# Reordering the work of five engine queues in a two-layer hybrid decoder step on eight cores

## The chip, the cores and the metric

The kernel runs on the eight cores of one Trainium2 chip. Each core computes one prompt sequence of the batch and one eighth of the sample group, with no traffic between cores. The metric is device time in microseconds (us) of the slowest core. The trace is one profiled execution, read on its slowest core (core 2).

## The reference

The program is one inference step of a decoder trunk of two layers. Two groups share the weights: prompts (8 sequences of 2048 tokens, no state) and samples (128 sequences of 4 tokens, with conv states and a cached memory of 256 tokens). The model width is 1024. Per layer:

```
h = rmsnorm(x); z = h @ w_in      # a_val a_gate | gb gc hb | uv | xd | gates 4 x 1024
A: silu(layernorm(conv31(a_val * sigmoid(a_gate)))) @ w_a_out
B: (gb * conv3(gc * hb)) @ w_b_out
C: u, v = gelu(uv); (u * (W_s layernorm(v) + b), chunks of 128) @ w_c_out
D: ((trailing means over 2/4/8/16 of xd) - xd, per group w_d_grp) * scale_d @ w_d_out
x += (sum_i sigmoid(gate_i) * y_i) @ w_mix_out
x += softmax(rmsnorm(x) w_q . mem_k / 16) mem_v @ w_xo       # 4 heads, 256 memory tokens
a, b = conv3(rmsnorm(x) @ w_up)   # 2 x 2816 channels
x += (silu(a) * b) @ w_down
```

After the second layer comes a final RMSNorm. The outputs are both groups' activations, the new conv, pool and FFN states, the last chunk's v rows and the prompt's memory keys and values. Matmul operands are bf16, sums fp32.

## The kernel before

**Tiling and stages.** Channels lie on the partitions, tokens on the free axis. A core's 2048 prompt tokens are worked in four passes, `PASSES`: pass i is layer i // 2, half i % 2, with 1024 tokens in two tiles A and B of 512. The core's 16 sample sequences (64 tokens) ride along: their mixer block and queries in the passes of the first half (0 and 2, `s_mix`), their attention output and FFN in those of the second (1 and 3, `s_ffn`). The sample group's key products (`pe_qk_s`, 16 units `ck`) are computed from the cached keys in passes 0 and 2, spread over the up and down stages; the value products (`pe_av_s`) in passes 1 and 3. Each pass runs mixers, merge, attention, up, down (`pe_program`, L919).

**Order.** Each engine has one queue, written out by hand in a function of its own per stage: `pe_*` (TensorE), `act_*` (ScalarE), `dve_*` (VectorE), `pool_*` (GpSimd), `sp_*` (SyncE). A queue never reorders; engines meet through counting semaphores (`q.wait_ge(*act.at("sq", ...))` waits until ScalarE's operation of that name is done).

**PSUM** is four slots of 128 x 1024 fp32, dealt round robin: `take` (L337) gives a product the next slot and waits until the product that had it four takes earlier has been read out by ScalarE and VectorE. Each `take` in TensorE's order, small or large, moves the round on by one.

**Weights** come as units of 512 KB (128 x 2048 bf16) into nine SBUF slots, in the order that `unit_rows` (L1955) writes out. GpSimd issues each load in `pool_unit` (L2009); a load first waits until TensorE has marked the unit that held the slot, nine units earlier, as released (`pe.mark("unit", ...)`). In the same queue stand two GpSimd computations: the builder of diagonal conv weights (L2016) and the product silu(a) * b of each of 22 FFN channel groups (`pool_fin`, L2024).

**The mixers.** `pe_mixers` (L799), `act_mixers` (L1228) and `dve_mixers` (L1775) hold the hand-made interleaving of the two tiles. The norm's squares of a tile (`act_sq`, written over HB) feed a sum over the channels by matmuls with ones (`pe_ms`), its inverse root (`act_stat`), then eight products x * g * r on VectorE (`dve_hb`). `act_sig` is the sigmoid of branch A's gate, `dve_glu` its product, `dve_d` the trailing means of branch D, `pe_ln` and `act_lnstat` a layer norm over channels with the suffix a or c, `pe_tr` transposes the normed v of branch C, `pe_sp` applies the position mixer, `pe_cv` are the input projections of B and C, `pe_wdg` the grouped map of D. Conv B reads diagonal weights that ScalarE scales (L1089).

**The merge.** Eight output blocks o of 128 channels; for each, the four branches i in order 0 to 3 (A, B, C, D): a gate product (16 matmuls of 128 x 512) in one slot and the branch's output product (8) in another; ScalarE takes the sigmoid, VectorE multiplies and adds. In sample passes `pe_merge_s` (L563) follows each block with all four branches of the samples in one slot, and there the gate units (each two blocks wide) and branch units are released, at odd o.

**Attention, up, down.** `pe_attention` (L863): per tile and 128-token block, scores, exp, probability, transposition, value product and output projection. `pe_up` (L723): 22 channel groups j, halves a = 0 and 1, a slot for each (j, a) with both tiles; ScalarE's centre tap (L1187) and two more taps by VectorE (L1719) drain it. A unit index u covers j = 2u and 2u + 1, and in sample passes one key product follows each u; the other five stand in the down stage:

```
DN_QK = ((11,), (12, 13), (14,), (15,))
```

`pe_down` (L775) takes a slot for A and one for B, then multiplies k = 0 to 19 of both tiles, then k = 20, 21. `dve_down` (L1757) adds the results to x and interleaves the eight norm products of the next pass's tile A.

## Time and profile before

| what | us |
|---|---|
| median of 3 runs | 3114.03 |
| lowest, highest | 3110.14, 3114.13 |
| the profiled execution | 3111.72 |
| its span on core 2 | 3110.2 |
| spans of the eight cores | 3085.9 to 3110.2 |
| mean granted TensorE clock | 0.962 to 0.967 |
| TensorE busy | 2793.0 (90%) |
| VectorE, ScalarE, GpSimd busy | 1558.6, 1157.0, 478.5 |

The span runs from the first to the last instruction of the core; the execution's own time is 1.5 us more. Engines are named PE (TensorE matmul), PEld (its weight load), DVE (VectorE), ACT (ScalarE), POOL (GpSimd), SP (SyncE). A granted clock of 1.00 is 2.4 GHz. A bracket behind a row of a timeline, as in [3.37 <-DVE ARENA L1695], is the engine's idle time ahead of that row and what ended it. A waits row is headed by the waiting instruction and, behind the arrow, the engine, tile and line that released it.

### The profile page before, as it was taken

How to read it: one execution, taken by the hardware profiler on the slowest of the kernel's cores; microseconds unless marked ns; L12 is line 12 of the kernel's file. 1: busy time of each engine (PE TensorE's matmuls, PEld its weight loads, DVE VectorE, ACT ScalarE, POOL GpSimd, SP SyncE). 2: the span in 40 equal slices, each digit the busy share in tenths (PEclk: the TensorE clock that was granted, in tenths of full speed). 3: DMA queues.
4: the chain of work that ended last, by engine and by line, in shares of the span. 5: the costliest groups of instructions: out<-in, count | busy, mean ns of one | idle time of the engine just before them, and what ended most of it. 6: DMA issues, size and time to landing. Idle time of an engine off the chain costs nothing.

```text
span 3110.2 us, 45394 instructions; the slowest of 8 cores (3085.9 to 3110.2 us)
## 1 busy us (share of the span) xinstructions
PE 2793.0 (90%) x17311; PEld 1349.4 (43%) x17584; DVE 1558.6 (50%) x2057; ACT 1157.0 (37%) x1857; POOL 478.5 (15%) x547
## 2 busy tenths in 40 slices
PE   3889999899899999899987999988998899988998
PEld 1444444344344444444443444443443444444444
DVE  3553335564265444678245533455624554356862
ACT  2552225343055213456135411243414632243541
POOL 2000010143110011033110001002420100111330
PEclk9999999999899999999998999999999999999999
DMA  7634363365844456434555435434566445553432
GB/s 173 136 55 84 65 119 62 68 105 98 190 97 95 79 94 122 75 63 71 142 127 115 78 65 119 89 64 78 104 118 168 88 78 105 105 109 54 76 67 77
DMA packets 113044, 301.44 MB, mean 97 GB/s; under 512 B 12672, under 2 KB 37632, under 8 KB 112768
## 3 DMA queue, kind: packets, MB, share of 16 engines
q0 software_dynamic: 63056, 226.85, 41.5%
q1 hardware_dynamic: 49776, 71.68, 8.4%
q8 instruction: 144, 2.36, 0.3%
q14 instruction: 68, 0.56, 0.1%
HBM read 477.55 MB, written 27.87 MB: 163 GB/s over the span
## 4 chain that ended last, share of the span: by engine, by line
PE 74%; DVE 9%; issue 6%; ACT 6%; DMA 3%; POOL 1%; DVEq 0%; ACTq 0%; SPq 0%; POOLq 0%
PE PSA L349 59%; PE PSA L750 10%; PE PSA L421 2%; DVE FT L1719 2%; DMA WS<-w_in 2%; PE PSA L482 2%; DVE ARENA L1545 1%; DVE HB L1443 1%; PE PSA L719 1%; ACT FT L1187 1%; POOL ARENA L2027 1%; ACT HB L951 1%; DMA PP<-pp 1%; DVE ARENA L1695 1%; DMA WS<-w_down 0%
## 5 line engine op out<-in xcount | busy, mean ns | idle before, releaser
L349 PE MATMUL PSA<-HB,WS 128*128 128x512 bf16 x6788 | 1549.5, 383 | 78.4 <-DVE FT L1719 41.4
L349 PEld LDWEIGHTS PSA<-HB,WS 128*128 128x128 bf16 x6976 | 678.6, 99 | 897.6 <-issue 126.9
L349 PE MATMUL PSA<-ARENA,WS 128*128 128x512 bf16 x2144 | 513.3, 390 | 53.2 <-DVE ARENA L1695 19.2
L1719 DVE SCALAR_TENSOR_TENSOR FT<-PSA,PP,FT 128x1023 f32<-128x1023 f32 (+1 forms) x352 | 433.2, 1277 | 179.0 <-ACT HF L1191 175.9
L349 PEld LDWEIGHTS PSA<-ARENA,WS 128*128 128x128 bf16 x2176 | 214.8, 100 | 317.7 <-issue 81.9
L750 PE MATMUL PSA<-ARENA,WS 128*128 128x512 bf16 x1374 | 313.5, 388 | 24.1 <-DVE FT L1719 12.4
L1120 ACT ACTIVATE FT<-PSA 128x1024 f32<-128x1024 f32 x128 | 131.1, 1024 | 508.9 <-PE PSA L349 508.8
L1187 ACT ACTIVATE FT<-PSA,PP 128x1024 f32<-128x1024 f32 x176 | 210.5, 1205 | 283.1 <-POOL ARENA L2027 158.3
L1629 DVE TENSOR_TENSOR FT<-PSA,FT 128x1024 f32<-128x1024 f32 x96 | 117.6, 1225 | 300.4 <-PE PSA L349 300.4
L2027 POOL TENSOR_TENSOR ARENA<-FT 128x1024 bf16<-128x1024 f32 x88 | 208.0, 2364 | 277.0 <-ACT FT L1200 271.7
L750 PEld LDWEIGHTS PSA<-ARENA,WS 128*128 128x128 bf16 x1408 | 139.1, 100 | 192.1 <-issue 36.4
L951 ACT ACTIVATE HB<-XT 128x1024 bf16<-128x1024 f32 x104 | 107.6, 1054 | 294.9 <-DVE XT L1656 155.3
L1443 DVE SCALAR_TENSOR_TENSOR HB<-XT,PP,STAT 128x512 bf16<-128x512 f32 x192 | 134.3, 765 | 146.6 <-ACT STAT L960 137.3
L1656 DVE TENSOR_TENSOR XT<-XT,PSA 128x1024 f32<-128x1024 f32 x80 | 97.6, 1220 | 178.7 <-PE PSA L349 122.9
L2022 POOL DMA_DIRECT2D WS<-w_in x128 | 69.2, 545 | 600.2 <-PE PSA L349 368.2
L349 PE MATMUL PSA<-HB,ONES 128*128 128x512 bf16 x217 | 60.2, 422 | 64.4 <-ACT HB L951 63.9
L1656 DVE TENSOR_TENSOR FT<-XT,PSA 128x1024 f32<-128x1024 f32 x16 | 19.5, 1222 | 186.0 <-PE PSA L750 186.0
L1629 DVE TENSOR_TENSOR CU<-PSA,FT 128x1024 f32<-128x1024 f32 x32 | 39.2, 1225 | 138.5 <-PE PSA L349 127.8
L2022 POOL DMA_DIRECT2D WS<-w_up x88 | 47.5, 545 | 320.0 <-PE PSA L349 320.0
L1200 ACT ACTIVATE FT<-FT 128x1024 f32<-128x1024 f32 x88 | 94.0, 1068 | 3.6 <-DVE FT L1719 3.6
L2022 POOL DMA_DIRECT2D WS<-w_br x32 | 17.2, 539 | 442.1 <-PE PSA L349 442.1
L1632 DVE TENSOR_TENSOR CU<-CU,FT 128x1024 f32<-128x1024 f32 x64 | 78.5, 1226 | 6.7
...
## 6 DMA issues: line engine op xcount, KB each, us to landing
WS<-w_in POOLq DMA_DIRECT2D x128, 512.0 KB, 9.4
...
```

What stands on the lines that cost most here:

```text
L349: ins = q.e.matmul(out, lhs, rhs, start=(i == 0), stop=(i == len(terms) - 1))
L750: ins = q.e.matmul(out, w[k // 8](k % 8), src(k), start=(k == 0), stop=(k == 21))
L951: q.e.activation(HB[:, 2 * u:2 * u + 2, t.cols], src, AF.Square).then_inc(*act.inc("sq", nm, p.i, t.name, u))
L1120: q.e.activation(fw(i), of("mg", p.i, o, i), AF.Sigmoid).then_inc(*act.inc("ps", "mg", p.i, o, i))
L1187: q.e.activation(fw(r), of("up", p.i, j, a), AF.Identity, bias=ppc(l, "ffn_conv_b", jc), scale=ppc(l, "ffn_conv_w", jc * 3 + 2)) \
L1200: q.e.activation(fw(2 * j % 4), fw(2 * j % 4), AF.Silu).then_inc(*act.inc("silu", p.i, j))
L1443: q.e.scalar_tensor_tensor(out=HB[:, c, t.cols], in0=XT[:, c, t.cols], scalar=ppc(p.l, gname, c), in1=STAT[:, t.cols], op0=ALU.mult, op1=A ...
L1629: q.e.tensor_tensor(out=acc if i == 0 else gs, in0=of("my", p.i, o, i), in1=gs, op=ALU.mult).then_inc(*dve.inc("ps", "my", p.i, o, i))
L1656: q.e.tensor_tensor(out=out, in0=x, in1=two(of(stage, p.i, t.name, u)), op=ALU.add).then_inc(*dve.inc("ps", stage, p.i, t.name, u))
L1719: q.e.scalar_tensor_tensor(out=fw(r)[:, s:GW], in0=of("up", p.i, j, a)[:, 0:GW - s], scalar=ppc(l, "ffn_conv_w", jc * 3 + k), in1=fw(r)[:, ...
L2022: q.e.dma_start(out=tile[:, 0:width], in_=src).then_inc(filled, 16)
L2027: q.e.tensor_tensor(out=FIN[:, j, :], in0=fw(2 * j % 4), in1=fw((2 * j + 1) % 4), op=ALU.mult).then_inc(*pool.inc("fin", p.i, j))
```

## The change

No product of the prompt group is added or removed; the order of the queues changes, and the grouping of some small ones.

- Merge: the branches are worked in the order `BRANCHES = (2, 3, 0, 1)`, each waiting for its own input. The sample gates and outputs of a branch are computed at odd o for both blocks of its units, right behind that branch's prompt products, with a slot each, and the units are released there.
- Key products: all 16 in the up stage, two behind each of the units u = 0 to 4, one behind 5 to 10. Their weight units move with them.
- Up: the sum of B's squares takes its slot ahead of the first three groups; for j = 0 the taps go (1,0), (0,0), (1,1), (0,1).
- Down: B's slot is taken behind A's first 40 matmuls. VectorE's norm products 2 to 7 of the next pass go behind the residual of B's last piece.
- Mixers: transposes and u product of A ahead of A's layer norm a, the position mixer of A behind the B-branch products, the layer norm c of B behind it. ScalarE squares B and the samples ahead of A's second sigmoid (in pass 3 behind it); VectorE splits the trailing means of A around the two gated products.
- Attention: scores, transpositions and value products in another order on three engines; two of four output copies of B go from VectorE to ScalarE.
- Program start: ScalarE no longer waits for parameters and constants ahead of its first squares; SyncE loads the parameters after two of the four quarters of x.

```diff
+BRANCHES = (2, 3, 0, 1)
...
-DN_QK = ((11,), (12, 13), (14,), (15,))
+UP_QK = [(2 * u, 2 * u + 1) if u < 5 else (5 + u,) for u in range(11)]
...
+        def y_ready(q, p, i, name):
+            q.wait_ge(*(act if i in (0, 3) else dve).at("yin", i, p.i, name))
+
...
-                for i in range(4):
+                for i in BRANCHES:
...
+                        y_ready(q, p, i, t.name)
...
+                    if p.s_mix and o % 2 == 1:
+                        pe_merge_s(q, p, o, i)
                 if p.s_mix:
-                    pe_merge_s(q, p, o)
...
+        def pe_merge_s(q, p, o, i):
+
+            y_ready(q, p, i, "S")
+            d = take(q, "mS", p.i, o, i)
+            for h in range(2):
+                w = wcol(("in", p.i, 16 + 4 * i + o // 2), h)
+                mms(q, PSA[:, d + h * NST:d + (h + 1) * NST], [(w(k), HS[:, k, :]) for k in range(8)])
+            for h in range(2):
+                w = branch_col(p, i, o - 1 + h)
+                ins = mms(q, PSA[:, d + 512 + h * NST:d + 512 + (h + 1) * NST], [(w(k), YS[:, i, k, :]) for k in range(4)])
+            ins.then_inc(*pe.inc("mS", p.i, o, i))
+            pe.mark("unit", "in", p.i, 16 + 4 * i + o // 2)
+            pe.mark("unit", "br", p.i, o // 2, i // 2)
...
+            q.wait_ge(*dve.at("ps", "o", p.i, t.name, 3 if t is TA else 2))
+            if t is TB:
+                q.wait_ge(*act.at("ps", "o", p.i, "B", 3))
...
         def pe_up(q, p):
             first = [(0, 0), (0, 1), (1, 0)]
+            ms = take(q, "ms", "n3", p.i, "B")
             at = [take(q, "up", p.i, j, a) for j, a in first]
             groups = [(j, a, d) for (j, a), d in zip(first, at)]
             up_first(q, p, groups[:2], TA)
-            pe_ms(q, p, "n3", TB)
+            pe_ms(q, p, "n3", TB, ms)
             up_first(q, p, groups[2:], TA)
             up_first(q, p, groups, TB)
             for u in range(11):
...
                 if p.s_mix:
-                    pe_qk_s(q, p, u)
+                    for si in UP_QK[u]:
+                        pe_qk_s(q, p, si)
...
-            if p.s_mix:
-                for si in DN_QK[o2]:
-                    pe_qk_s(q, p, si)
...
-            at = [take(q, "dn", p.i, t.name, 0) for t in (TA, TB)]
+            at = {}
...
-                for t, d in zip((TA, TB), at):
+                for t in (TA, TB):
+                    if k0 == 0:
+                        at[t] = take(q, "dn", p.i, t.name, 0)
...
             pe_a(q, p, TB, 1)
+            pe_tr(q, p, TA)
+            pe_cv(q, p, TA, 10, "cu")
             pe_ln(q, p, "a", TA)
             if p.s_mix:
                 pe_conv_s(q, p)
             pe_cv(q, p, TB, 12, "cv")
-            pe_cv(q, p, TA, 10, "cu")
-            pe_ln(q, p, "c", TB)
+            pe_sp(q, p, TA)
             if p.s_mix:
                 zs(q, p, ("cu", p.i, "S"), [win(p, 10 + c // 2, c % 2) for c in range(4)], "n1")
                 pe_sp_s(q, p)
-            pe_tr(q, p, TA)
-            pe_sp(q, p, TA)
+            pe_ln(q, p, "c", TB)
             pe_cv(q, p, TB, 10, "cu")
...
             for u in range(4):
                 pe_q(q, p, TB, u)
-                pe_scores(q, p, TA, u)
-                if p.s_ffn:
+                for b in ((0,), (1, 2), (3,), ())[u]:
+                    pe_scores(q, p, TA, b)
+                if p.s_ffn and u < 2:
                     pe_av_s(q, p, 12 + u)
-            if p.s_mix:
-                q.wait_ge(*dve.at("hb", "n2", p.i, "S", 7))
-                proj_s(q, p, ("q", p.i, "S"), "wq", lambda k: HS[:, k, :])
             pe_pt(q, p, TA, 0)
             pe_scores(q, p, TB, 0)
             pe_pt(q, p, TA, 1)
+            if p.s_mix:
+                q.wait_ge(*dve.at("hb", "n2", p.i, "S", 7))
+                proj_s(q, p, ("q", p.i, "S"), "wq", lambda k: HS[:, k, :])
+            if p.s_ffn:
+                pe_av_s(q, p, 14)
+                pe_av_s(q, p, 15)
+            for h in range(4):
+                pe_av(q, p, TA, h)
             pe_scores(q, p, TB, 1)
-            pe_av(q, p, TA, 0)
-            pe_av(q, p, TA, 1)
             pe_scores(q, p, TB, 2)
-            pe_av(q, p, TA, 2)
-            pe_av(q, p, TA, 3)
+            pe_xo(q, p, TA, 0)
             pe_scores(q, p, TB, 3)
-            pe_xo(q, p, TA, 0)
+            pe_xo(q, p, TA, 1)
             pe_pt(q, p, TB, 0)
-            pe_xo(q, p, TA, 1)
             pe_xo(q, p, TA, 2)
             pe_pt(q, p, TB, 1)
             pe_xo(q, p, TA, 3)
...
+        def act_o(q, p, t, h):
+            q.wait_ge(*pe.at("o", p.i, t.name, h))
+            q.e.copy(O[:, 2 * h:2 * h + 2, t.cols], two(of("o", p.i, t.name, h))).then_inc(*act.inc("ps", "o", p.i, t.name, h))
...
             act_sig(q, p, TA, 0)
-            act_sig(q, p, TA, 1)
+            if p.s_mix:
+                act_sq_s(q, p, "n1")
+            if last:
+                act_sig(q, p, TA, 1)
             for u in range(4):
                 act_sq(q, p, "n1", TB, u)
             if not last:
+                act_sig(q, p, TA, 1)
                 act_stat(q, p, "n1", TB)
             if p.s_mix:
-                act_sq_s(q, p, "n1")
                 act_stat_s(q, p, "n1")
...
             act_sig(q, p, TB, 1)
+            act_tr(q, p, TA)
+            act_gelu(q, p, TA, "cu", 0)
+            act_gelu(q, p, TA, "cu", 1)
             act_lnstat(q, p, "a", TA)
             if p.s_mix:
                 act_conv_s(q, p)
             act_cv(q, p, TB)
-            act_gelu(q, p, TA, "cu", 0)
-            act_gelu(q, p, TA, "cu", 1)
-            act_lnstat(q, p, "c", TB)
...
-            act_tr(q, p, TA)
+            act_lnstat(q, p, "c", TB)
             act_vn(q, p, TB)
             act_gelu(q, p, TB, "cu", 0)
             act_gelu(q, p, TB, "cu", 1)
...
-                act_exp(q, p, TA, u)
-                if p.s_ffn:
+                for b in ((0,), (1, 2), (3,), ())[u]:
+                    act_exp(q, p, TA, b)
+                if p.s_ffn and u < 2:
                     act_av_s(q, p, 12 + u)
+            act_pt(q, p, TA, 0)
+            act_pt(q, p, TA, 1)
...
-            act_exp(q, p, TB, 0)
-            act_pt(q, p, TA, 1)
+            if p.s_ffn:
+                act_av_s(q, p, 14)
+                act_av_s(q, p, 15)
             act_exp(q, p, TB, 1)
             act_exp(q, p, TB, 2)
             act_exp(q, p, TB, 3)
+            act_sq(q, p, "n3", TA, 0)
             act_pt(q, p, TB, 0)
-            act_sq(q, p, "n3", TA, 0)
             act_sq(q, p, "n3", TA, 1)
             act_pt(q, p, TB, 1)
             act_sq(q, p, "n3", TA, 2)
+            act_o(q, p, TB, 1)
+            act_o(q, p, TB, 3)
             act_sq(q, p, "n3", TA, 3)
...
-            q.wait_ge(cst_in, 16)
-            q.wait_ge(*dve.at("const"))
...
+        def dve_d(q, p, t, cs=(0, 1, 2, 3)):
...
+            if cs[0] == 0:
...
+            for c in cs:
...
-                for k in (1, 0):
-                    for a in range(2):
...
+                for k, a in ((1, 0), (0, 0), (1, 1), (0, 1)) if j == 0 else ((1, 0), (1, 1), (0, 0), (0, 1)):
...
+                    q.wait_ge(*act.at("ps", "up", p.i, j, a))
+                    q.wait_ge(*dve.back(1 if j == 0 else 2))
...
             dve_dn_s(q, p, 2)
             if p.i + 1 < len(PASSES):
-                dve_hb(q, PASSES[p.i + 1], "n1", TA, "g_mix")
+                dve_hb(q, PASSES[p.i + 1], "n1", TA, "g_mix", 0, 2)
             dve_res(q, p, "dn", TB, 3)
             dve_dn_s(q, p, 3)
+            if p.i + 1 < len(PASSES):
+                dve_hb(q, PASSES[p.i + 1], "n1", TA, "g_mix", 2, 8)
 
         def dve_mixers(q, p):
             l, last = p.l, PASSES[p.i - 1] if p.i == 3 else None
...
-            dve_d(q, p, TA)
-            dve_glu(q, p, TA, 0)
-            dve_glu(q, p, TA, 1)
+            if last:
+                dve_glu(q, p, TA, 0)
+                dve_d(q, p, TA, (0, 1))
+                dve_glu(q, p, TA, 1)
+                dve_d(q, p, TA, (2, 3))
+            else:
+                dve_d(q, p, TA, (0, 1, 2))
+                dve_glu(q, p, TA, 0)
...
                 dve_lncast_s(q, p, "a")
             dve_lncast(q, p, "c", TB)
+            dve_sp(q, p, TA)
             dve_ln(q, p, "c", TB)
...
-            dve_prob(q, p, TA, 3)
+            dve_o(q, p, TA, 0)
+            dve_o(q, p, TA, 1)
+            dve_o(q, p, TA, 2)
+            dve_o(q, p, TA, 3)
             dve_max(q, p, TB, 1)
             dve_prob(q, p, TB, 0)
-            dve_o(q, p, TA, 0)
-            dve_o(q, p, TA, 1)
             dve_max(q, p, TB, 2)
             dve_prob(q, p, TB, 1)
-            dve_o(q, p, TA, 2)
-            dve_o(q, p, TA, 3)
             dve_max(q, p, TB, 3)
             dve_prob(q, p, TB, 2)
             dve_res(q, p, "xo", TA, 0)
             dve_prob(q, p, TB, 3)
             for u in range(1, 4):
                 dve_res(q, p, "xo", TA, u)
-            for h in range(4):
-                dve_o(q, p, TB, h)
+            dve_o(q, p, TB, 0)
+            dve_o(q, p, TB, 2)
             if p.s_ffn:
                 dve_res_s(q, p, "xo")
             dve_res(q, p, "xo", TB, 0)
...
                     if o % 2 == 0:
-                        for i in range(4):
+                        for n, i in enumerate(BRANCHES):
                             win_rows(16 + 4 * i + o // 2)
-                            if i % 2 == 0:
+                            if n % 2 == 0:
                                 row(("br", p.i, o // 2, i // 2), w_br[l, i // 2, o // 2])
...
                 for o2 in range(4):
                     for part in range(3):
                         kc = min(8, 22 - 8 * part)
                         row(("dn", p.i, o2, part), w_down[l, o2][:, 2048 * part:2048 * part + 256 * kc], 256 * kc)
-                    if p.s_mix:
...
             q = Queue(e)
-            for u in range(4):
-                sp_x(q, PASSES[0], TA, u)
+            sp_x(q, PASSES[0], TA, 0)
+            sp_x(q, PASSES[0], TA, 1)
             q.e.dma_start(out=PPt[:], in_=pp_d).then_inc(cst_in, 16)
+            sp_x(q, PASSES[0], TA, 2)
+            sp_x(q, PASSES[0], TA, 3)
             q.e.dma_start(out=XS[:], in_=xsT).then_inc(xs_in, 16)
```

## Rows read from the trace of the kernel before

**Rows 1.** The page, engines: busy us, share of the span, instructions.

```profile
PE 2793.0 (90%) x17311; PEld 1349.4 (43%) x17584; DVE 1558.6 (50%) x2057; ACT 1157.0 (37%) x1857; POOL 478.5 (15%) x547
```

**Rows 2.** TensorE's waits in the whole span: us in total, times, longest.

```profile
PE PSA L349 <- ACT HB L951: 63.9, 6, 26.9
PE PSA L349 <- DVE FT L1719: 41.4, 26, 4.9
PE PSA L456 <- ACT ARENA L1050: 22.3, 4, 6.0
...
PE PSA L349 <- DMA WS<-w_br: 15.7, 6, 4.7
...
PE PSA L750 <- DVE FT L1719: 12.4, 3, 4.5
...
PE PSA L349 <- ACT HS L969: 9.1, 3, 3.5
...
PE PSA L750 <- DMA WS<-w_down: 6.1, 1, 6.1
...
PE PSA L349 <- DMA WS<-w_in: 5.0, 5, 1.8
...
PE PSA L349 <- DMA WS<-w_mix_out: 3.6, 3, 1.7
PE PSA L750 <- ACT CUS L1224: 3.5, 1, 3.5
```

**Rows 3.** Timeline, TensorE, attention of pass 0: start, us, what, idle before.

```profile
526.52 5.30 PE L349 MATMUL PSA<-ARENA,WS 128*128 128x512 bf16 x16 [3.37 <-DVE ARENA L1695]
```

**Rows 4.** Timeline, TensorE and VectorE, one unit of the up stage, pass 0.

```profile
610.27 0.54 PE L349 MATMUL PSA<-QS,WS 128*128 128x4 bf16 x16
610.68 3.61 PE L349 MATMUL PSA<-HB,WS 128*128 128x512 bf16 x16
614.68 5.56 PE L349 MATMUL PSA<-HB,WS 128*128 128x512 bf16 x24 [0.40 <-DVE FT L1719]
...
611.96 3.66 DVE L1719 SCALAR_TENSOR_TENSOR FT<-PSA,PP,FT 128x1023 f32<-128x1023 f32 x3 [0.70 <-ACT HF L1191]
```

**Rows 5.** Timeline, ScalarE at program start; TensorE at starts of passes 0 and 3.

```profile
21.53 1.28 ACT L951 ACT_TABLE_LOAD   x1 [21.53 <-DMA PP<-pp]
...
69.86 3.52 PE L349 MATMUL PSA<-HB,ONES 128*128 128x512 bf16 x8 [14.76 <-ACT HB L951]
...
2399.57 3.57 PE L349 MATMUL PSA<-HB,ONES 128*128 128x512 bf16 x8 [7.98 <-ACT HB L951]
```

**Rows 6.** Timeline, TensorE and ScalarE, mixers of pass 0.

```profile
129.08 3.57 PE L349 MATMUL PSA<-SQ,ONES 128*128 128x512 bf16 x8 [7.61 <-DVE SQ L1465]
...
165.62 4.74 PE L349 MATMUL PSA<-HB,WS 128*128 128x512 bf16 x14 [5.60 <-DVE YS L1840]
...
175.05 4.73 ACT L1089 ACTIVATE ARENA<-PSA,PP 128x512 bf16<-128x512 f32 x8
```

**Rows 7.** Windows: us, busy PE PEld DVE ACT POOL, clock, DMA share, GB/s.

```profile
508.00:557.00 49.00, 38.95 (x280) 21.13 (x283) 28.97 (x30) 22.14 (x54) 3.72 (x7) 0.93 0.36 65
1244.00:1292.00 48.00, 39.47 (x296) 21.89 (x298) 29.67 (x31) 21.78 (x54) 4.25 (x8) 0.89 0.42 78
574.00:599.00 25.00, 15.26 (x68) 5.82 (x69) 15.19 (x17) 7.17 (x10) 3.41 (x3) 0.86 0.23 43
...
614.68:743.80 129.12, 125.11 (x691) 57.82 (x704) 86.73 (x79) 60.48 (x88) 54.04 (x43) 1.00 0.62 105
```

**Rows 8.** Timeline, TensorE, VectorE, GpSimd, turns to pass 1 and pass 2.

```profile
847.38 8.86 PE L421 MATMUL PSA<-HB,WS 128*128 128x512 bf16 x31 [8.51 <-DVE SCS L1699]
...
836.54 8.97 DVE L1443 SCALAR_TENSOR_TENSOR HB<-XT,PP,STAT 128x512 bf16<-128x512 f32 x8 [8.24 <-ACT STAT L960]
1566.61 5.39 DVE L1443 SCALAR_TENSOR_TENSOR HB<-XT,PP,STAT 128x512 bf16<-128x512 f32 x8 [8.87 <-ACT STAT L960]
...
840.63 3.67 POOL L2016 TENSOR_TENSOR WS<-ID,PP 128x2048 bf16<-128x2048 f32 x1
```

147 lines of the change are left out of this document (61 added, 86 removed).

## The prediction

> **What bounds the kernel now.** I read the page first: TensorE is busy for 2793.0 of 3110.2 us [rows 1]. The change removes no large product, so it can only win what TensorE stands still (some 295 us over the trace's gaps, which modelled matmul ends blur) and the time at the lower of the granted clock's two levels, 1.2 instead of 2.4 GHz. Second comes the list of TensorE's waits [rows 2]: no single cause owns the idle time; it is a hundred waits of 1 to 8 us on VectorE (FT), ScalarE (HB, ARENA) and weight loads. Third, the timelines at these places, because a wait costs twice: before 526.52 TensorE stood for 3.37 us, and the 16 matmuls behind it took 5.30 us [rows 3]; 16 such matmuls behind no gap take 3.61 [rows 4]. So a gap of this kind costs 1.7 us on top; I call that one slow stretch. Last, windows tell how full the engines and DMA are.
>
> **The change part by part.** Terms are us saved of the profiled execution, 3111.72 us (span 3110.2).
>
> *Start of the program: 3.5.* ScalarE waits for the parameter load until 21.53, loads its table (1.28) and only then squares [rows 5]; TensorE's first sum starts at 26.9 (the longest HB wait) [rows 2]. In the new order it squares each quarter of x as it lands, only the last quarter being behind the parameter load in SyncE's queue. Left are one square (a fourth of the 4 us between 22.8 and 26.9) and a hand-over behind about 21.5 to 22: 23.4. The parameters' other readers come later than that. Bounds 0 to 5.
>
> *Sum of tile B's squares at each pass start: 44.5.* The squares stand in ScalarE's queue behind the second sigmoid of A, which waits for VectorE's gated product, which stands behind all of A's pools. The four waits run from 14.76 (pass 0) to 7.98 (pass 3) [rows 5], together 35.5 of the HB row's 63.9, which holds the 26.9 too; the sample sum waits 3.5 in passes 0 and 2, 6.9 of the HS row's 9.1 [rows 2]. The eight matmuls of a sum show 3.5 us, half of a clean 16 is 1.8 [rows 4, 5]; slow stretches add 7.5 over the four passes. The change puts the squares ahead of that sigmoid (in pass 3, where ScalarE's norm of the last pass is in the way, the gated product goes ahead of the pools). In pass 0 I take 5.4 back: weights and tile B are still landing, and the next product needs the slot that the later sigmoid drains. 35.5 + 6.9 + 7.5 - 5.4 = 44.5. Bounds 25 (VectorE late for the next product by half of each wait) and 50.
>
> *Mixers up to conv B: 22.* In each sample pass (0 and 2) TensorE stands 7.61 for the squares of a layer norm [rows 6], about 5.6 for the transposed tile (the ARENA row has four) [rows 2] and 5.60 for the next product [rows 6], with two slow stretches: 22.2. Transposes, u product and position mixer of A move into these gaps. What comes in their place: the layer norm of C on B queues on VectorE behind the position mixer's two operations of 1.22 (3.66/3) [rows 4], with the hand-over 3.1; conv B starts when ScalarE has made the eight diagonals, which took 4.73 [rows 6]; one slow stretch. 22.2 - 3.1 - 4.7 - 1.7 = 12.7, taken as 13, twice. Passes 1 and 3 have no sample work to fill with. Their wait of some 5.5 goes, but conv B hangs on ScalarE, which comes to the diagonals 2 us later than now behind the moved layer norm: -2 each. 26 - 4 = 22; bounds 0 and 45.
>
> *Merge of the sample passes: 30.* A gate unit is held until all four branches have been read for the samples at the end of an odd output block; load n waits for the release of unit n-9. TensorE waits 15.7 for w_br, 5.0 for w_in, 3.6 for w_mix_out [rows 2]. Released branch by branch, the loads are spread. The sample gates become 16 pieces a pass with the same matmuls; each takes a slot and a small operation of ScalarE and one or two of VectorE, beside which both have time (1.2 us each per branch, against TensorE's 5). 24.3 and four slow stretches at the longer waits, rounded to 30; if the pieces' slots are late half the time it is 12. Bounds 12 and 32. Branches C and D first, B and A last: nothing, as TensorE stands there for weights alone.
>
> *Attention: 31.* In its middle TensorE is idle for 49.00 - 38.95 = 10.1 us in pass 0 and 48.00 - 39.47 = 8.5 in pass 1, at clocks of 0.93 and 0.89 [rows 7]. With two slow stretches each: 13.5 and 11.9. Scores move ahead, A's value products come behind the copies, two of B's outputs go to ScalarE. Left are about 4.1 and 5.6 at the first output projection and the last scores, as the exp of B is now behind A's copies. 9.4 x 2 + 6.3 x 2 = 31; bounds 8 and 45.
>
> *Start of the up stage: 22.* TensorE stands for 9.7 of 25 us there in pass 0, clock 0.86 [rows 7]. Of the FT row's 41.4 [rows 2], 0.40 at each of 18 later units is 7.5; the other 34 are two waits in each pass, 8.8 in a sample pass and 8.2 in the others. In the new order B's sum takes its slot first and VectorE drains the first group with its second operation. New: 1.6 for the last residual of xo in sample passes, 1.0 for the sample sum in the others. Pass 0: 8.8 - 1.6 - 3.0 (the stall below, at the first unit) - 0.8 (the slower rate behind it) = 3.4. Pass 1: 8.2 - 1.0 + 0.3 = 7.5. Twice each: 22; bounds 8 and 32.
>
> *Body of the up stage: -37.* Sample passes now have two key products behind each of the first five units, where there was one. Each takes a slot, and slots go round by four. Behind one product, the second group of the next unit needs the slot of group (2u+1, 0); it starts at 614.68 after a wait of 0.40, 4.38 after the end (610.3) of the unit's last group: ScalarE's copy, then the second of VectorE's three operations from 611.96 [rows 4]. Behind two products it is the first group that needs this slot, 3.6 us earlier. The stall is 4.38 - 0.41 (the first product) - 0.40 (the old wait) - 0.54 (the second product, gone from the down stage) = 3.0. Four units: 12.1, and a slow stretch of 1.6 behind each, 6.4: 18.5 a pass, 37 for two. If VectorE's order lets it be hidden it is nothing; if each stall slows the whole unit it is 30 a pass. Bounds 0 and -60. Each moved key load is one more issue in GpSimd's queue ahead of its products; GpSimd is busy for 54.04 of 129.12 us [rows 7], so that is free.
>
> *Start of the down stage: 24.* TensorE takes two slots at once and stands for VectorE's and ScalarE's last reads: 12.4 and 3.5 in the two L750 rows, 15.9 [rows 2]. Now A's slot is enough and B's is taken behind 40 matmuls. With two slow stretches per pass, which begin after 4 us gaps, less what remains of them, 8: 24; bounds 14 and 26.
>
> *w_down in pass 0: 9.* One wait of 6.1 [rows 2] and about 3 of lower clock around it: two key units stood in the ring ahead of those weights. Bounds 3 and 9.
>
> *Turn of a pass: 6.5.* TensorE waits 8.51 at the first projection of pass 1, for VectorE's key sum behind eight norm products [rows 8]. The sum is gone from here; two of the products stay ahead of B's last residual, six go behind it. What then sets the start are these products: they took 8.97 here, with a GpSimd operation of 3.67 in their midst, and 5.39 at the next turn without one [rows 8]. I take 6 + 0 + 0.5; bounds 0 and 15. The overlap costs 3.6 by these rows. The Trainium skill, page "SBUF — State Buffer", section "SBUF: two separate sides", says that a GpSimd operation and a VectorE operation with two SBUF operands exclude each other for a whole instruction; by that rule, the trace agrees (8.97 against 5.39), and without it the sum would be 8.5 higher over the turns.
>
> Sum: 3.5 + 44.5 + 22 + 30 + 31 + 22 - 37 + 24 + 9 + 6.5 = 155.5. The profiled execution, 3111.72, becomes 2956.2; it is 2.3 under the median of the runs, 3114.03, so the median after is 2958.
>
> **The rivals.** *B: half of the soft gains is given back, 3005 (2985 to 3040).* TensorE runs out of each removed wait into the next, since VectorE and ScalarE have the same work in the same chain. For: VectorE is busy for 28.97 and ScalarE for 22.14 of 49 us in attention [rows 7]. Against: over a span VectorE is busy half of the time [rows 1]. Starts at 25, mixers at 8, attention at 18 take 19.5 + 14 + 13 = 46.5 off the sum: 3114 - 109 = 3005.
>
> *A: the up stall isn't there, 2921.* VectorE, idle for a third of the stage (86.73 of 129.12) [rows 7], might drain in time. Against: it can't begin on a group before TensorE ends it, so being ahead doesn't shorten the 4.38. 2958 - 37 = 2921.
>
> *D: the key loads decide, slower, 3136.* The first five units of up in sample passes now need four loads of 512 KB in 18 us where three came in 14.9 (four groups of 3.6 and a product). The DMA share there is 0.62 [rows 7]. If loads land one behind another at 9.5 us, a unit takes 38, 20 more in ten units, and w_down, 15, is late behind them: 3114 - 155.5 - 37 + 200 + 15 = 3136. It decides from 9.3 us a load, where they cost the 192.5 that all else saves. Against: three units in 14.9 us are 5.0 each at a share of 0.62, and four in 18.2 are 4.6 each.
>
> *E: the order doesn't matter, 3108 to 3120*: each wait moves to its neighbour, 3114.
>
> **How the numbers follow.** Forecast 0.55, B 0.28, A 0.10, D 0.04, E 0.03. The likeliest's own range is 2930 to 2985. The range of 8 in 10 takes in A's value and most of B: 2920 to 3030. A measurement of this kernel can tell 0.2%, 6 us, from no change. Faster: forecast, B and A, 0.93; same, 0.03, is E's; slower, 0.04, is D's.
>
> **What would show it.** Right: no waits over 1 us on w_br, w_in, w_mix_out and w_down; the HB row down to about 25; in the up stages of passes 0 and 2 four or five waits of about 3.3 on the taps, at a granted clock below today's 1.00 [rows 7], and none in passes 1 and 3; no wait over 1 us at the first matmul of down; conv B of passes 1 and 3 no earlier within its pass. Wrong: up stages as long as before (A); waits of 4 us and more on HB or YS in all four mixers (B); WS loads at the head of TensorE's waits (D).

## The result

The changed kernel takes 2980.3 us (2979.4 to 2980.5) where the kernel before took 3112.2 in the same session: a ratio of 0.9575, interval 0.9557 to 0.9594. The forecast was 2958 and the range 2920 to 3030, so the direction and the range held and the size was 22 us too good: the profiled execution saved 131 us (3111.7 to 2980.5), not 155.5. (Some executions of this program are disturbed and several per cent longer; all times below are medians of the others, and each ratio is taken to the kernel before on the same chip.)

The page's engines (of core 5, now the slowest):

```profile
PE 2788.7 (94%) x17584; PEld 1343.5 (45%) x17584; DVE 1548.8 (52%) x2041; ACT 1173.5 (39%) x1885; POOL 477.1 (16%) x547
```

The span and granted clock of two cores:

```profile
core 2: 2971.6 us, clock 0.974
...
core 5: 2979.0 us, clock 0.973
```

TensorE's busy time is nearly what it was [rows 1]; its idle time shrank and the clock rose from 0.963 to 0.974. TensorE's waits on core 2 (us in total, times, longest), which answer to [rows 2]:

```profile
PE PSA L351 <- DVE FT L1736: 45.6, 28, 3.7
PE PSA L351 <- ACT HB L954: 24.7, 3, 22.2
PE PSA L424 <- DVE HB L1461: 15.0, 6, 4.3
PE PSA L519 <- ACT ARENA L1009: 14.0, 4, 4.9
PE PSA L351 <- DVE HS L1467: 8.6, 1, 8.6
```

Gone from this core's list are w_br, w_in, w_mix_out and w_down and both L750 rows; of HB, 2.5 us are left beyond the 22.2 of the program start. FT, second before at 41.4, now leads, but it is another wait: not at the start of up and down, but once per unit in the up stages of passes 0 and 2. The wait of 8.6 for VectorE's HS is new, and so is L519 (the grouped map of D waits for ScalarE's GELU).

I split core 2 by the starts of its stages in the timeline of TensorE and set my terms beside the difference (us saved, passes 0 to 3; the five key products of 0.54, which moved from down to up, are counted where they stand):

```
                              measured                   sum    predicted
program start                 4.6                        4.6      3.5
pass start to A's conv       11.0  11.4  14.3   7.4     44.1     51.0 (44.5 + turns 6.5)
A's conv to B's conv         13.0  -3.0  13.0  -3.4     19.6     22
B's conv to merge            -2.0  -0.1  -0.6  -0.1     -2.8      0
merge                        16.8   0    13.9   0       30.7     30
attention                     9.8   5.5   9.8   5.4     30.5     31
up                          -20.4   6.9 -18.7   7.5    -24.7    -20.4 (22 - 37 - 5.4)
down                         17.4   5.2   8.4   5.4     36.4     38.4 (24 + 9 + 5.4)
core 2                                                 138.4    155.5
```

The time is 7.4 us worse than core 2 shows, as core 5 is now the slowest: before it was the fastest one, at 3085.9, and won 107 us where core 2 won 139. The mean of the eight spans went from 3099.2 to 2974.3, 125 us.

### The profile page after: what moved, and what is told of

It reads as the page before. It is cut to its first block, busy times and chain, and to the rows that moved or that the text cites. A ratio compares the mean times of both kernels' runs of the same rounds, so it can differ in the third digit from the quotient of the medians.

```text
span 2979.0 us, 45759 instructions; the slowest of 8 cores (2971.1 to 2979.0 us)
## 1 busy us (share of the span) xinstructions
PE 2788.7 (94%) x17584; PEld 1343.5 (45%) x17584; DVE 1548.8 (52%) x2041; ACT 1173.5 (39%) x1885; POOL 477.1 (16%) x547
## 4 chain that ended last, share of the span: by engine, by line
PE 81%; DVE 7%; issue 5%; ACT 5%; DMA 2%; SPq 0%; DVEq 0%; POOL 0%; ACTq 0%; POOLq 0%
PE PSA L351 65%; PE PSA L751 10%; DVE FT L1736 2%; PE PSA L485 2%; DVE HB L1461 2%; PE PSA L424 1%; PE PSA L718 1%; DMA ARENA<-wsS 1%; DMA XT<-xpT 1%; DVE ARENA L1563 1%; DVE XT L1673 0%; ACT L990 0%; ACT ARENA L1009 0%; ACT FT L1160 0%; ACT ARENA L1043 0%
## 5 line engine op out<-in xcount | busy, mean ns | idle before, releaser
L351 PE MATMUL PSA<-HB,WS 128*128 128x512 bf16 x6976 | 1570.0, 383 | 53.2 <-DVE FT L1736 39.2
L351 PE MATMUL PSA<-ARENA,WS 128*128 128x512 bf16 x2176 | 506.1, 383 | 19.4 <-ACT QS L1187 6.5
L751 PE MATMUL PSA<-ARENA,WS 128*128 128x512 bf16 x1408 | 306.3, 379 | 0.0
L1461 DVE SCALAR_TENSOR_TENSOR HB<-XT,PP,STAT 128x512 bf16<-128x512 f32 x192 | 142.5, 805 | 133.8 <-ACT STAT L963 115.1
L1160 ACT ACTIVATE FT<-PSA,ATT 128x256 f32<-128x256 f32 x128 | 59.3, 479 | 46.1 <-DVE ATT L1692 40.6
## 6 DMA issues: line engine op xcount, KB each, us to landing
WS<-cvN POOLq DMA_DIRECT2D x32, 512.0 KB, 10.3
```

What stands on the lines that cost most here:

```text
L351: ins = q.e.matmul(out, lhs, rhs, start=(i == 0), stop=(i == len(terms) - 1))
L751: ins = q.e.matmul(out, w[k // 8](k % 8), src(k), start=(k == 0), stop=(k == 21))
L1461: q.e.scalar_tensor_tensor(out=HB[:, c, t.cols], in0=XT[:, c, t.cols], scalar=ppc(p.l, gname, c), in1=STAT[:, t.cols], op0=ALU.mult, op1=A ...
```

## The stall in the up stage, and how it goes

One unit of the up stage, pass 0, core 2: TensorE and, behind the dots, VectorE. It answers to [rows 4].

```profile
539.62 15.54 PE L351 MATMUL PSA<-HB,WS 128*128 128x512 bf16 x62 [3.67 <-DVE FT L1736]
554.99 0.94 PE L351 MATMUL PSA<-QS,WS 128*128 128x4 bf16 x32
559.40 1.04 PE L351 MATMUL PSA<-HB,WS 128*128 128x512 bf16 x4 [3.47 <-DVE FT L1736]
...
556.68 3.66 DVE L1736 SCALAR_TENSOR_TENSOR FT<-PSA,PP,FT 128x1023 f32<-128x1023 f32 x3 [0.69 <-ACT HF L1202]
```

The last group of the unit ends at 555.0, the first of the next starts at 559.40, 4.4 later, as in the sum (4.38). In between TensorE has 0.94 us of key products. And the wait costs twice: the 62 matmuls behind one take 15.5 instead of 14.0 us (as many without a wait ahead of them took 13.98), 1.6 more.

**e1: one key product behind each of ten groups.**

```diff
+J_QK = [(j,) if j < 10 else (5 + j // 2,) if j % 2 else () for j in range(22)]
 # pe_up, in the loop over j, behind the two halves a:
+                    if p.s_mix and j % 2 == 0:
+                        for si in J_QK[j]:
+                            pe_qk_s(q, p, si)
 # behind the unit: J_QK[2 * u + 1]; dve_up reads J_QK[j] behind each j
```

> The changed kernel (2980.3 us) with the same 16 key products in the up stage, at the same units, but one behind each of the groups j = 0 to 9 instead of two behind each second one. Loads, their order and their rate stay the same. Theory of the slots: the first group of a unit again finds a slot that a small product had, so the waits of 3.47 us on the taps and the slower matmuls behind them go in passes 0 and 2. In the trace these are 17.4 of large waits, 2.7 of smaller ones at the first unit and 8 of lower clock per pass; some 3 come back at the first units. The up stage of passes 0 and 2 falls from 197 to 172 to 176 us, the time to 2930 to 2940. Rival, the loads of four units in one unit's time set the pace: the up stage stays within 5 us of 197 and the waits change their name to the weights, 2975 to 2980. Rival, the doubled work of VectorE between the taps causes it: half of the gain, 2955.

Measured: 2949.6, ratio 0.9470 (0.9441 to 0.9500). The up stages of passes 0 and 2 went from 197.0 and 195.7 to 180.9 and 182.6 us. The loads were the same and in the same order, so the rival with the loads falls. The time alone doesn't decide on the rival with VectorE: 2949.6 misses my 2930 to 2940 and lies nearer to its 2955, and the key sums on VectorE were spread too. The trace of the changed kernel decides. Behind the three taps shown above VectorE has

```profile
560.26 0.28 DVE L1716 COPY SCS<-PSA 128x32 f32<-128x32 f32 x2
```

so the key sums come after TensorE's group has started at 559.40, and ahead of these taps VectorE stood idle for 0.69 us: its extra work isn't in the way. The waits of 3.47 are gone in e1; two of 3.5 and 3.9 stay at the first units, more than I expected, and they are what e1 lacks.

**e9: behind j = 1 to 16 instead.**

```diff
+J_QK = [(j - 1,) if 1 <= j <= 16 else () for j in range(22)]
+UP_QK = [J_QK[2 * u] + J_QK[2 * u + 1] for u in range(11)]
```

> The changed kernel with one key product behind each of the groups j = 1 to 16, none behind j = 0. With one behind j = 0 the up stage of passes 0 and 2 had 181 to 183 us: two waits of 3.5 and 3.9 on the taps right at the first units. Theory of the slots: the product behind j = 0 makes the next group want a slot of the first three, so these two waits go in part, and 173 to 178 us are left, 2936 to 2944 for the whole. Rival, the two waits belong to the first taps on VectorE whatever stands there (the kernel before had 4.9 and 3.9): 181 again, 2948 to 2951.

Measured: 2937.1, ratio 0.9426 (0.9407 to 0.9445); the up stages take 175.0 and 174.8 us. The whole stage in pass 0 as a window (us, busy PE, PEld, DVE, ACT, POOL, clock, DMA share, GB/s), first in the changed kernel, then in e9:

```profile
513.80:710.80 197.00, 171.11 (x951) 77.97 (x969) 112.62 (x109) 76.65 (x111) 66.22 (x56) 0.92 0.64 96
```

```profile
511.40:686.40 175.00, 164.75 (x969) 74.78 (x969) 112.29 (x110) 76.52 (x110) 66.76 (x57) 0.99 0.66 113
```

The first units of e9 in TensorE's timeline:

```profile
530.24 0.54 PE L352 MATMUL PSA<-QS,WS 128*128 128x4 bf16 x16 [0.45 <-DVE FT L1740]
533.12 8.75 PE L352 MATMUL PSA<-HB,WS 128*128 128x512 bf16 x32 [2.34 <-DVE FT L1740]
541.71 0.54 PE L352 MATMUL PSA<-QS,WS 128*128 128x4 bf16 x16
542.12 3.61 PE L352 MATMUL PSA<-HB,WS 128*128 128x512 bf16 x16
546.02 3.61 PE L352 MATMUL PSA<-HB,WS 128*128 128x512 bf16 x16 [0.29 <-DVE FT L1740]
```

Same matmuls (x951 and x969: some records are missing), same taps (112.6 and 112.3 us of VectorE), same loads at a share of 0.64 and 0.66: 22 us less, at a clock of 0.99 instead of 0.92, and a wait of 0.3 where one of 3.5 stood. So the stall with its slower matmuls is worth 43 us of the whole kernel, 2980.3 to 2937.1, and the two up stages by themselves give 22.0 + 20.9; my term was 37 with 0.8 and 3.0 more in the start of up, 2 x 3.8, together 44.6.

**e2: five key products back in the down stage.**

```diff
+UP_QK = [(u,) for u in range(11)]
+DN_QK = ((11,), (12, 13), (14,), (15,))
 # pe_down, dve_down and unit_rows take DN_QK[o2] as in the kernel before
```

> The changed kernel with the key products as in the kernel before: one behind each of the 11 units of up, five in the down stage. The up stage of passes 0 and 2 falls by 20 to 24 us by the theory of the slots. The down stage takes 2.7 us a pass back for the products, and in pass 0 the wait for w_down returns, 6 us and up to 3 at the lower clock, if the place of the two key units in the ring was its cause; the turn to pass 1 gets the key sum on VectorE back, 0 to 4. So 2940 to 2955. If the wait for w_down doesn't return, my term of 9 belonged to something else. If the loads set the pace of up, 2975 to 2980.

Measured: 2943.3, ratio 0.9446 (0.9417 to 0.9475). The up stages fall to 170.5 and 170.3; down in pass 0 rises from 77.7 to 91.2. TensorE there:

```profile
744.70 21.98 PE L752 MATMUL PSA<-ARENA,WS 128*128 128x512 bf16 x88 [8.36 <-DMA WS<-w_down]
...
780.00 2.75 PE L425 MATMUL PSA<-HB,WS 128*128 128x512 bf16 x12 [1.31 <-DVE SCS L1720]
```

The wait for w_down is back, 8.4 us, and 88 matmuls behind it take 22.0 instead of 19.1. In e9, whose up stage is as short but whose key units stay out of the down stage, no wait for w_down is in core 2's list. So the term "w_down in pass 0: 9" stood on the right cause, the place of the key units in the ring; here it is worth 11.3.

## The start of pass 0, and a port that two engines share

Core 2, changed kernel. TensorE, then VectorE, then GpSimd:

```profile
68.03 5.75 PE L351 MATMUL PSA<-HS,WS 128*128 128x64 bf16 x128 [8.57 <-DVE HS L1467]
...
58.23 2.04 DVE L1955 CAST WST<-ARENA 128x1024 bf16<-128x1024 f32 x1 [3.97 <-POOL ARENA L2064]
61.85 4.37 DVE L1957 CAST WSS<-ARENA 64x512 bf16<-64x512 f32 x1 [1.57 <-POOL ARENA L2070]
66.14 1.64 DVE L1467 SCALAR_TENSOR_TENSOR HS<-XS,PP,STATS 128x64 bf16<-128x64 f32 x8
...
57.04 1.09 POOL L2064 TENSOR_SCALAR_AFFINE_SELECT ARENA<-ARENA 128x1024 f32<-128x1024 f32 x1 [31.72 <-DMA ARENA<-wsS]
62.27 3.65 POOL L2038 TENSOR_TENSOR WS<-ID,PP 128x2048 bf16<-128x2048 f32 x1
```

I had taken 5.4 us back here for weights and slots. What stands in the way is VectorE's queue: the casts of the position mixer's matrices wait for GpSimd's masking, which waits for a load that lands at 57. With the old start this lay in the shade of TensorE's wait of 14.76 [rows 5]; that wait gone, it is the next one.

This start differs from core to core, with the landing of that load (53.6 to 59.9 in the changed kernel), so no single core prices it. From the first projection of pass 0 to A's convolution the cores take 57.0 to 65.7 us before, median 61.2, and 52.1 to 57.3 in the changed kernel, median 54.4. The 11.0 of core 2 in the table is at the high end; the medians differ by 6.8.

**e3: the casts behind the norm products.**

```diff
-            if p.i == 0:
-                dve_wst(q)
             if p.s_mix:
                 dve_hb_s(q, p, "n1", "g_mix")
             dve_hb(q, p, "n1", TB, "g_mix")
+            if p.i == 0:
+                dve_wst(q)
```

> The changed kernel with one move in pass 0: VectorE's casts of the position mixer's matrices, which wait for GpSimd's masking and that for a load, stand behind the norm products of the samples and of tile B instead of ahead of them. Theory: the new wait of TensorE at the sample products of pass 0 (8.6 us on core 2, 9.9 on core 5, by HS) is VectorE standing for these casts (5.5 us of waits and 6.4 for casts that took 1.1 before). The wait falls below 1 us; up to 2 come back at the layer norm of C, whose ScalarE copy waits for the casts. 2971 to 2975. Rival, TensorE was bound there by weights and by the load of tile B, as I had it in the prediction: less than 2 us change, 2978 to 2981.

Measured: 2984.6, ratio 0.9581 (0.9559 to 0.9603). No gain; my expectation missed. The stretch to A's convolution even grew, from a median of 54.4 to 60.3 us. TensorE, ScalarE, VectorE and GpSimd of this kernel, core 2:

```profile
70.08 3.57 PE L351 MATMUL PSA<-HS,WS 128*128 128x64 bf16 x64 [5.09 <-DVE HS L1467]
78.65 1.87 PE L351 MATMUL PSA<-HS,WS 128*128 128x64 bf16 x32 [5.00 <-ACT ARENA L1009]
...
76.19 1.28 ACT L1009 ACT_TABLE_LOAD   x1 [15.19 <-DVE WSS L1957]
...
61.11 8.71 DVE L1467 SCALAR_TENSOR_TENSOR HS<-XS,PP,STATS 128x64 bf16<-128x64 f32 x8 [3.59 <-ACT STATS L978]
...
61.53 1.63 POOL L2067 TENSOR_SCALAR_AFFINE_SELECT ARENA<-ARENA 64x512 f32<-64x512 f32 x1
63.29 1.67 POOL L2070 TENSOR_SCALAR_AFFINE_SELECT ARENA<-ARENA 64x512 f32<-64x512 f32 x1
65.49 3.65 POOL L2038 TENSOR_TENSOR WS<-ID,PP 128x2048 bf16<-128x2048 f32 x1
```

Two things ate the gain. The sample products came out of the queue, but now lay beside GpSimd's 7 us of masking and diagonals and took 8.71 instead of 1.64. And the wait of 5.0 behind it is for a PSUM slot: ScalarE's GELU of A's v overwrites what the casts read, so it stood 15.19 us until they were done, and held the slot.

**e10: the first diagonals ahead of the masking.**

```diff
             q.wait_ge(cst_in, 16)
+            q.wait_ge(*dve.at("hb", "n1", 0, "A", 7))
+            q.e.dma_start(out=CUS[:, 0:4 * FW], in_=st_a[0].rearrange("p c s j -> p (c s j)")).then_inc(cus_in, 16)
+            pool_unit(q, *rows[8])
+            pool_wst(q)
```

> The changed kernel with the first diagonal builder of pass 0 run by GpSimd right after the norm products of tile A, where VectorE stands for 5.3 us, instead of behind the masking. Theory of the shared port: the cast of 4.37 us that lay beside it takes 0.4, the sample norm products start 4 us earlier, TensorE's wait for HS goes from 8.6 to 4.6: 2975 to 2977. Rival, the cast was slow because of its data or the masking (1.6 + 1.9 us before it): no change, 2979 to 2981.

Measured: 2976.5, ratio 0.9567 (0.9528 to 0.9605): by time this interval holds both outcomes. The trace tells them apart. TensorE, VectorE and GpSimd, core 2:

```profile
68.63 5.44 PE L351 MATMUL PSA<-HS,WS 128*128 128x64 bf16 x128 [4.62 <-DVE HS L1467]
...
66.39 0.42 DVE L1957 CAST WSS<-ARENA 64x512 bf16<-64x512 f32 x1 [1.58 <-POOL ARENA L2070]
66.73 1.64 DVE L1467 SCALAR_TENSOR_TENSOR HS<-XS,PP,STATS 128x64 bf16<-128x64 f32 x8
...
61.57 1.10 POOL L2064 TENSOR_SCALAR_AFFINE_SELECT ARENA<-ARENA 128x1024 f32<-128x1024 f32 x1 [22.78 <-DMA ARENA<-wsS]
```

The cast went from 4.37 to 0.42, as expected for a shared port, and from the landing of the masks' load to the sample norm products it now takes 5.2 us (61.57 to 66.73) instead of 9.1 (57.04 to 66.14). That the wait reads 4.62 instead of 8.57 is no proof by itself: on this core TensorE also came 4.5 us later, having stood 4.0 for w_in. The core gained only 1.1 us up to A's convolution, because the masks' load landed at 61.6 instead of 57.0; over the eight cores the stretch to A's convolution fell from a median of 54.4 to 51.6. Whether the state load, which moved ahead with the diagonals, delays the masks' load wasn't tried.

**e4: the diagonals of passes 1 and 3 moved up.** At the turn to pass 1 of the changed kernel, TensorE, VectorE and GpSimd, which answer to [rows 8]:

```profile
794.65 7.03 PE L424 MATMUL PSA<-HB,WS 128*128 128x512 bf16 x23 [4.26 <-DVE HB L1461]
...
789.91 7.91 DVE L1461 SCALAR_TENSOR_TENSOR HB<-XT,PP,STAT 128x512 bf16<-128x512 f32 x6
...
790.30 3.65 POOL L2038 TENSOR_TENSOR WS<-ID,PP 128x2048 bf16<-128x2048 f32 x1
```

```diff
+                if p.g == 1:
+                    win_rows(14, 15, 2, 0, 3)
+                    row(("dw", p.i, 0), None)
+                    win_rows(1, 12, 13)
+                    row(("dw", p.i, 1), None)
```

> The changed kernel with the first of GpSimd's two diagonal builders of passes 1 and 3 moved three loads up in the ring, so that it runs before the last units of w_down are released and no longer beside the norm products of the turn. Theory of the shared port: six products took 7.91 us beside it instead of 4.0 at 0.67 each; the waits at the turns to passes 1 and 3 fall from 4.3 to below 1 us, 6 to 8 us in sum, 2972 to 2974. Rival, the products are slow for another reason (order, ScalarE): the products still take 7.5 to 8 us, no change, 2979 to 2981. A later load of a projection weight could take back up to 4.

Measured: 2969.8, ratio 0.9534 (0.9504 to 0.9563), 10.5 us, more than the 6 to 8 that I expected. The same rows in e4:

```profile
792.97 5.34 PE L424 MATMUL PSA<-HB,WS 128*128 128x512 bf16 x24 [0.41 <-DVE HB L1461]
...
792.08 4.06 DVE L1461 SCALAR_TENSOR_TENSOR HB<-XT,PP,STAT 128x512 bf16<-128x512 f32 x6
...
781.22 3.65 POOL L2044 TENSOR_TENSOR WS<-ID,PP 128x2048 bf16<-128x2048 f32 x1
```

Six products took 7.91 beside a GpSimd operation of 3.65 and 4.06 without it: the difference, 3.85, is the whole of GpSimd's operation. On core 2 a wait of 3.4 us for B's squares behind it takes most of the gain back; over the eight cores the stretch from the turn to A's convolution fell from a median of 45.4 to 39.9 us in pass 1 and from 52.8 to 48.4 in pass 3.

The Trainium skill, page "SBUF — State Buffer", section "SBUF: two separate sides", says that a GpSimd operation that reads SBUF and a VectorE operation with two SBUF inputs, or any GpSimd operation and one of VectorE in a 2-port mode, exclude each other for a whole instruction. The four places seen here agree: 3.6 us lost before, 3.85 in e4 and 3.95 in e10, each beside a GpSimd operation of 3.65 or 3.67, and 7.1 in e3 beside operations of 6.95 together.

## The other parts, undone one at a time

**e8: pass starts.**

```diff
             act_sig(q, p, TA, 0)
-            if p.s_mix:
-                act_sq_s(q, p, "n1")
-            if last:
-                act_sig(q, p, TA, 1)
+            act_sig(q, p, TA, 1)
             for u in range(4):
                 act_sq(q, p, "n1", TB, u)
             if not last:
-                act_sig(q, p, TA, 1)
                 act_stat(q, p, "n1", TB)
             if p.s_mix:
+                act_sq_s(q, p, "n1")
                 act_stat_s(q, p, "n1")
 # and dve_d(q, p, TA) whole ahead of both dve_glu
```

> The changed kernel with the old order at the pass starts: squares of B and of the samples behind A's second sigmoid, VectorE's gated products behind all of A's pools. On core 2 the stretch from pass start to A's convolution gave 11.0, 7.2, 13.5 and 8.4 us, 40 in sum, of my 44.5: 3018 to 3022. Rival, in pass 0 VectorE's wait for the masked matrices is hidden again behind the old wait: 4 less, 3014 to 3018.

Measured: 3017.1, ratio 0.9688 (0.9674 to 0.9703), 37 us, in the range of the rival. On core 5 the four mixers lose 1.2, 9.8, 15.7 and 10.3, but in pass 0 core 5 is the slowest of the changed kernel: on core 2 the stretch to A's convolution loses 6.3 there (54.4 to 60.7), and the median of the eight cores goes from 54.4 to 59.1. Passes 1 to 3 carry most of it; in pass 0 the gain is smaller, since either wait stands there.

**e5: the middle of the mixers in passes 1 and 3.**

```diff
+            if p.s_mix:
+                pe_tr(q, p, TA)
+                pe_cv(q, p, TA, 10, "cu")
             pe_ln(q, p, "a", TA)
 # else branch: cu of A, ln c of B, tr and sp of A in the old order; ScalarE and VectorE alike
```

> The changed kernel with the old order between A's convolution and conv B in passes 1 and 3 alone, on TensorE, ScalarE and VectorE. On core 2 that stretch went from 57.6 to 60.6 us in pass 1 and from 58.9 to 62.3 in pass 3. Theory of the prediction: there is no sample work to fill with, the diagonals come later, so the old order is 3 us faster in each: 2973 to 2975. Rival: the stretch is longer because VectorE and ScalarE arrive later from the earlier start, and the old order would have its 5.2 us wait and more: 2980 to 2984.

Measured: 2979.1, ratio 0.9577 (0.9558 to 0.9596), no difference; the 2973 to 2975 that I expected missed. On core 2 the stretch between the convolutions of pass 1 is 58.7 us, 1.9 better than 60.6, with the old wait of 5.22 in it. Over the eight cores its median fell from 60.6 to 58.0 in pass 1 and from 61.8 to 59.4 in pass 3, so the new order does lose 2 to 3 us in each. Why this doesn't reach the end isn't settled: 1.4 us each stand against it in the merge of pass 2, where nothing was changed, and in the up stage of pass 3.

**e7: the merge.** The four functions of the merge and the order of its units as in the kernel before.

```diff
-                for i in BRANCHES:
+                for i in range(4):
 ...
-                    if p.s_mix and o % 2 == 1:
-                        pe_merge_s(q, p, o, i)
                 if p.s_mix:
+                    pe_merge_s(q, p, o)
```

> The changed kernel with the old merge: branches 0 to 3, sample gates at the end of an odd block, units released there. On core 2 the merges of passes 0 and 2 fell from 226.2 and 223.3 to 209.5 us, on core 5 from 216.8 and 216.1 to 209.5. Theory of the release: the even cores go back by 31, the odd by 14; the slowest core is an even one and the time 3000 to 3008, with waits on w_br and w_in at the head. If the longer waits of the even cores came from neighbours being out of step in the old timing, they may now be those of the odd cores: 2992. Rival, the order of the branches gave it: only partly, under 2990.

Measured: 3011.2, ratio 0.9673 (0.9659 to 0.9687), 31 us, a little over the 3000 to 3008 expected, and the slowest core is an odd one. The merge of pass 0 takes 227.2 us on core 2, 233.0 on core 1, 230.3 on core 5 and 217.0 on core 6; before, it took 226.2 on core 2 and 216.8 on core 5. Cores 1 and 6 of e7:

```profile
PE PSA L351 <- DMA WS<-w_br: 15.7, 6, 3.3
```

```profile
PE PSA L351 <- DMA WS<-w_in: 6.9, 6, 1.6
```

The even cores had the longer waits in the profile before, and here cores 1, 2, 5 and 7 have them. The change of the kernel isn't the reason. In each of the 27 executions of the kernel before that are counted beside the experiments, on four chips, one core of each pair 0 and 1, 2 and 3, 4 and 5, 6 and 7 is 12 to 25 us longer than the other, and which of the two it is changes between executions of the same kernel; in e7 the difference is 14 to 22 us. In both profiles the longer core of each pair is the one with the long waits: 14.2 to 16.1 us on w_br against 5.8 to 7.0 before, 11.9 to 15.7 against 4.6 to 6.2 in e7. So they belong to one core of a pair of neighbours. With the new release all eight take 209.3 to 209.6 in pass 0, and the two of a pair differ by at most 8 us in the whole. What the two contend for isn't shown by these runs.

**e6: attention.** The four functions of attention as in the kernel before (TensorE's, shortened):

```diff
             for u in range(4):
                 pe_q(q, p, TB, u)
-                for b in ((0,), (1, 2), (3,), ())[u]:
-                    pe_scores(q, p, TA, b)
+                pe_scores(q, p, TA, u)
 ...
-            for h in range(4):
-                pe_av(q, p, TA, h)
             pe_scores(q, p, TB, 1)
+            pe_av(q, p, TA, 0)
+            pe_av(q, p, TA, 1)
```

> The changed kernel with the old attention on three engines. By the stage lengths of core 2 attention gave 9.8, 5.5, 9.8 and 5.4 us: 3011. By my own term (31) the same. If part of it only came from what lies around it (the up stage takes its slots otherwise now) 2995 to 3005.

Measured: 3018.5, ratio 0.9695 (0.9681 to 0.9710), 38 us, more than the 31. On core 3 the stretches behind the second sum lose 11.2, 5.4, 11.2 and 6.1, 34 us; the rest is spread over its mixers and up stages.

**e12: the slots of the down stage.**

```diff
-                    if k0 == 0:
-                        at[t] = take(q, "dn", p.i, t.name, 0)
+            at = [take(q, "dn", p.i, t.name, 0) for t in (TA, TB)]
```

> The changed kernel with the old start of the down stage: both slots are taken before the first matmul. Theory of the prediction: four waits of 3.5 to 4.5 us come back, 16 in sum, and the matmuls behind them run at the lower clock for a stretch, 8 more: 3004. If the clock is not touched by waits of this length, 2996. If VectorE now reads the last groups earlier, because its queue is shorter in sample passes (no key sums behind the down pieces), the waits are shorter: 2990 to 2996.

Measured: 3006.1, ratio 0.9645 (0.9611 to 0.9680), 26 us. TensorE's waits (core 2), and its first matmuls of the down stage:

```profile
PE PSA L751 <- DVE FT L1733: 15.4, 4, 4.1
```

```profile
720.02 15.26 PE L751 MATMUL PSA<-ARENA,WS 128*128 128x512 bf16 x57 [4.08 <-DVE FT L1733]
```

15.4 us of waits, and 57 matmuls in 15.3 us where 0.22 each makes 12.6: 2.7 more behind this wait. By the stages, down loses 6.9, 5.1, 6.9 and 5.2, 24.1 us: the term of 24, with its 8 of slower matmuls.

**e11: a version that beats both.** Key products behind j = 1 to 16 (e9), the diagonals of passes 1 and 3 up (e4) and the first diagonals ahead (e10), on the changed kernel.

> The changed kernel with key products behind j = 1 to 16, the diagonals of passes 1 and 3 moved up, and the first diagonals of pass 0 ahead of the masking. If the three do not touch each other their gains add: 40 + 10 + 4 off 2980, 2926 (2922 to 2932). If the weights become the limit in the up stage or at the turns once the stalls are gone: 2938 or more, with waits on WS at the head.

Measured: 2924.3, ratio 0.9384 (0.9364 to 0.9403). The three add up: 56 us under the changed kernel, where one by one they gave 43, 10.5 and 4, 190 under the one before, and no weight load is among the first waits. What leads the list on its slowest core, 3, is the program start and 40 small waits on the taps:

```profile
PE PSA L352 <- ACT HB L958: 26.0, 3, 22.6
PE PSA L352 <- DVE FT L1740: 17.9, 40, 2.5
PE PSA L520 <- ACT ARENA L1013: 14.9, 5, 6.0
```

## Why the forecast held, and where it was 22 us off

- *Program start:* 4.6 where 3.5 was forecast; the first sum starts at 22.19, not 23.4. In the experiments, which have the same start, it lies between 22.0 and 23.6 on core 2, so the 1.2 is no more than executions differ by.
- *Sum of B's squares, 44.5, and turns, 6.5:* 44.1 of 51 together. In pass 0 the step "5.4 back, for weights and slots" had the wrong cause and was too small: 8.57 came back, for VectorE's casts behind a load, beside GpSimd (e3, e10).
- *The turns* came to 6.5 by luck. I forecast 6, 0 and 0.5, and by the waits it is 4.25, 3.2 and -1.0. At the turn to pass 1 the wait went from 8.51 to 4.26: the lock of 3.85 stayed, as said. At the turn to pass 2, which I had put at nothing, a wait of 3.6 for the last sample residual fell to 0.4. At the turn to pass 3 the wait grew from 3.27 to 4.26. The rows of core 2, before and then after:

```profile
PE PSA L421 <- DVE SCS L1699: 11.8, 2, 8.5
PE PSA L421 <- DVE XS L1750: 3.6, 1, 3.6
...
PE PSA L424 <- DVE HB L1461: 15.0, 6, 4.3
PE PSA L424 <- DVE XS L1768: 0.4, 1, 0.4
```

  The prediction puts the lock at 8.5 over the turns without showing the working; e4, which takes it away, gives 10.5.
- *Mixers, 22:* 13.0 and 13.0 for 13 twice; -3.0 and -3.4 for -2 twice. Conv B and the matmuls around it cost 2.0 more in pass 0: two waits (4.23 and 2.13) stand ahead of it, and the granted clock in conv B is 0.77 where it was 1.00 before. I had no term for that.
- *Merge, 30; attention, 31; down, 24; w_down, 9:* each within 2 us by stages on core 2. Undone by itself, each costs what it was said to or more: 31 (e7), 38 (e6), 26 (e12) and 11 (e2). The merge's 30 holds for the core with the long waits; core 5 won 11 there. The bounds that I gave merge and attention, 12 to 32 and 8 to 45, were wider than was needed: where a wait is cut whole with its cause, its row is a good price.
- *Up, 22 - 37:* the mechanism, the count (five stalls a pass) and the size (3.47 for 3.3) are in the trace, and e1, e2 and e9 single it out. Term and product together came out 4 us worse than forecast: the first unit has waits of 0.45, 2.23 and 3.67.
- *The slowest core:* I summed the waits of core 2, the slowest before, and core 2 saved 138.4 of my 155.5. The last 7.4 come from taking the slowest of eight, for which I had no term. They aren't a part of the change that fails on core 5: 2.9 of them lie in the start of pass 0, where its masks' load landed at 59.9 instead of 57.0, and 3.2 in the up stage of pass 2, and in two other executions of the changed kernel the slowest cores are 2 (2978.6) and 3 (2977.9), with core 5 at 2969.0 and 2971.1. That core 5 won so much less than core 2 has another reason: it was 24 us shorter before, 17 of them in the merges of passes 0 and 2 (w_br 15.7 us on core 2, 6.0 on core 5) and 8 in the start of pass 0, and these the change removes where they are.

The signs named ahead came: no wait over 1 us on the four weights (one of 1.3 on w_in on core 1), HB at 24.7, five waits of about 3.5 on the taps in passes 0 and 2 at a clock of 0.92 and none in passes 1 and 3, none at the start of down, and conv B of passes 1 and 3 no more than 1 us earlier in its pass.

The rivals: the half given back (B, 3005) didn't come, as no stage but pass 0's start gave back more than 3.5 us. The hidden stall (A) was refuted by the trace. The key loads (D) didn't decide: the DMA share in up was 0.64, and 0.66 in e9, where the same loads came faster.
